# Centre taps of the key and query convolutions on ScalarE, row broadcasts issued by SyncE

**Trace summary.** The page is one execution under the profiler, slowest core; times in us unless marked ns, Lnnn a source line. Parts: engine busy times, 40 slices in busy tenths (PEclk is TensorE's granted clock), DMA queues, the critical chain, the costliest instruction groups (busy, mean ns, idle before and its releaser), DMA issues.

```text
span 852.3 us, 18212 instructions; the slowest of 8 cores (845.8 to 852.3 us)
## 1 busy us (share of the span) xinstructions
PE 777.9 (91%) x5996; PEld 727.6 (85%) x5996; DVE 536.5 (63%) x969; ACT 376.6 (44%) x672; POOL 521.8 (61%) x622
## 2 busy tenths in 40 slices
PE   4698997889999998999999998998998988999995
PEld 3688897889899988988899988988998868888884
DVE  3588847993352668148641667148567788788875
ACT  4687634424232433225432334225435555555553
POOL 1025466899545556158434556158357769999995
PEclk9789998999999999999999999999999979999998
DMA  8884433337753355423742256423365675777760
GB/s 255 281 281 158 142 125 126 123 148 201 85 125 63 99 89 136 26 76 124 100 86 55 99 95 138 26 75 124 134 187 190 208 247 180 252 228 256 232 216 26
DMA packets 34827, 123.99 MB, mean 145 GB/s; under 512 B 4544, under 2 KB 4704, under 8 KB 34736
## 3 DMA queue, kind: packets, MB, share of 16 engines
q1 hardware_dynamic: 32480, 116.63, 40.9%
q0 software_dynamic: 2256, 6.20, 10.7%
HBM read 122.26 MB, written 0.56 MB: 144 GB/s over the span
## 4 chain that ended last, share of the span: by engine, by line
PE 48%; POOL 20%; DVE 13%; issue 9%; DMA 5%; ACT 4%; DVEq 1%; SPq 0%; ACTq 0%; POOLq 0%
POOL f_lo L1571 14%; PE ps L453 13%; PE ps L455 12%; PE ps L454 12%; DMA w_raw<-in_wts 5%; POOL w_lo L1571 5%; PE ps L606 4%; ACT w_hi L781 2%; PE ps L491 1%; PE ps L492 1%; PE ps L590 1%; DVE w_lo L1065 1%; PE ps L596 1%; DVE g_b L1141 1%; DVE k_t L1188 1%
## 5 line engine op out<-in xcount | busy, mean ns | idle before, releaser
L1571 POOL TENSOR_TENSOR w_lo<-w_raw,w_hi 128x256 fp32r<-128x256 f32 x360 | 332.4, 957 | 188.3 <-ACT w_hi L781 187.9
L453 PE MATMUL ps<-h_hi,w_hi 128*128 128x256 f32 (+2 forms) x664 | 211.1, 318 | 11.8 <-POOL w_lo L1571 9.4
L454 PE MATMUL ps<-h_lo,w_hi 128*128 128x256 f32 (+2 forms) x664 | 206.4, 311 | 0.0
L455 PE MATMUL ps<-h_hi,w_lo 128*128 128x256 f32 (+2 forms) x664 | 206.3, 311 | 0.0
L781 ACT CAST w_hi<-w_raw 128x1024 fp32r<-128x1024 f32 x145 | 150.9, 1046 | 67.2 <-DMA w_raw<-in_wts 38.1
L453 PEld LDWEIGHTS ps<-h_hi,w_hi 128*128 128x128 f32 x664 | 128.0, 193 | 19.8 <-issue 13.5
L455 PEld LDWEIGHTS ps<-h_hi,w_lo 128*128 128x128 f32 x664 | 128.4, 193 | 6.4
L454 PEld LDWEIGHTS ps<-h_lo,w_hi 128*128 128x128 f32 x664 | 128.2, 193 | 6.0
L1065 DVE TENSOR_TENSOR w_lo<-w_raw,w_hi 128x1024 fp32r<-128x1024 f32 x55 | 71.8, 1306 | 77.1 <-ACT w_hi L781 75.1
L453 PE MATMUL ps<-w_hi,h_hi 128*128 128x256 f32 x320 | 90.6, 283 | 5.1 <-POOL w_lo L1571 4.6
L454 PE MATMUL ps<-w_lo,h_hi 128*128 128x256 f32 x320 | 90.0, 281 | 0.0
(11 more groups left out here) (275 smaller groups left out, 1726.1 us busy)
## 6 DMA issues: line engine op xcount, KB each, us to landing
w_raw<-in_wts SPq DMA_DIRECT2D x179, 512.0 KB, 4.3
f_raw<-in_wts SPq DMA_DIRECT2D x32, 512.0 KB, 4.7
x_in<-in_x SPq DMA_DIRECT2D x4, 512.0 KB, 8.5
x_in<-in_x SPq DMA_DIRECT2D x1, 2048.0 KB, 12.9
m_bc<-m_rows POOLq DMA_DIRECT2D x16, 128.0 KB, 8.5
a_bc<-a_rows POOLq DMA_DIRECT2D x16, 128.0 KB, 10.5
x_in<-in_ctx SPq DMA_DIRECT2D x1, 1024.0 KB, 7.4
x_win<-in_x POOLq DMA_DIRECT2D x1, 1024.0 KB, 10.7
```

What stands on the lines that cost most here:

```text
L453: mm(dst, s_hi, m_hi, start=first, stop=False)
L454: mm(dst, s_hi, m_lo, start=False, stop=False)
L455: return mm(dst, s_lo, m_hi, start=False, stop=last)
L1571: ins = gp.tensor_tensor(slots(n)[1][:, part], raw(n)[:, part], slots(n)[0][:, part].bitcast(F32), ALU.subtract)
```

**Timings so far.**

| what | before |
|---|---|
| median time | 854.68 us |
| the profiled execution: own time, span | 853.93 us, 852.3 us |
| TensorE matmuls, busy share | 91% |
| VectorE, ScalarE, GpSimd, busy share | 63%, 44%, 61% |
| chain that ended last, by engine | PE 48%, POOL 20%, DVE 13%, issue 9%, DMA 5%, ACT 4% |
| broadcasts `m_bc`, `a_bc`, issued by POOL | 16 and 16 of 128 KB, 8.5 and 10.5 us to landing |

**Computes.**

```python
def _conv1d_w3(x, w, b):
    xp = jnp.pad(x, ((0, 0), (1, 1), (0, 0)))
    return xp[:, :-2] * w[0] + xp[:, 1:-1] * w[1] + xp[:, 2:] * w[2] + b

def _mlstm_prep(p, qk_w, qk_b, g_b):
    qk = jax.nn.silu(_conv1d_w3(p[..., OFF_Q:OFF_V], qk_w, qk_b))
    ...
# per chunk, in both directions:
    w = jnp.exp(dmat - m_t[..., None])
    a_inter = jnp.exp(inter - m_t)
    s = jnp.einsum('bhtd,bhsd->bhts', qc, kc) * w
    num = (a_inter[..., None] * jnp.einsum('bhed,bhtd->bhte', c_mat, qc)
           + jnp.einsum('bhts,bhse->bhte', s, vc))
```

**Patch.** ScalarE makes the centre tap with weight and bias: of the context keys from PSUM, of the latent keys from the copy in `k_raw`, and of the query from PSUM. VectorE adds the two side taps. The broadcasts are issued by SyncE, between its weight loads, behind the same semaphore counts.

```diff
+BROADCAST = {TILE["late", g, 2 - g % 2]: g for g in range(H)}
...
+        def tap_of(at, j):
+            w, b = QKW + 2 * KT * at + j, QKB + j
+            return par[:, w:w + 1], par[:, b:b + 1]
...
@@ ScalarE, key, part 2
-                        nc.scalar.copy(kc_raw[:, 1:1 + TC], bank(e, TC)).then_inc(freed[e % RING], 1)
+                        nc.scalar.copy(kc_raw[:, 1:1 + TC], bank(e, TC))
+                        need(act, turned, 3 * g)
+                        need(act, s_full, g)
+                        weight, bias = tap_of(1, KT + g)
+                        fn(k_t[:, T:TA], bank(e, TC), ACT.Identity, scale=weight, bias=bias).then_inc(freed[e % RING], 1)
+                        for q in range(2):
+                            act.wait_ge(*drained(e - 1 - q))
+                        fn(rows4(k_t[:, 0:T]), k_raw[:, :, 1:1 + GRID], ACT.Identity, scale=weight,
+                           bias=bias).then_inc(kmid_ready, 1)
@@ ScalarE, query
                     src = bank(e, WCOLS)
+                    need(act, q_ready, g)
+                    weight, bias = tap_of(1, g)
+                    fn(q_c[:, :], src[:, LAT:LAT + WIN], ACT.Identity, scale=weight, bias=bias).then_inc(qmid_ready, 1)
@@ VectorE
+            def side_taps(dst, taps, j, ready=None):
+                for at in (0, 2):
+                    ins = vec.scalar_tensor_tensor(out=dst, in0=taps(at), scalar=tap_of(at, j)[0], in1=dst, op0=ALU.mult,
+                                                   op1=ALU.add)
+                    if at == 2 and ready:
+                        ins.then_inc(ready, 1)
+                    else:
+                        chain.step(ins)
...
-                    need(dve, turned, 3 * g)
-                    need(dve, s_full, g)
-                    conv3(k_t[:, T:TA], lambda k: kc_raw[:, k:k + TC], kw, p_(QKB + KT + g))
-                    conv3(rows4(k_t[:, 0:T]), lambda k: k_raw[:, :, k:k + GRID], kw, p_(QKB + KT + g), kconv_ready)
+                    dve.wait_ge(kmid_ready, g + 1)
+                    side_taps(k_t[:, T:TA], lambda k: kc_raw[:, k:k + TC], KT + g)
+                    side_taps(rows4(k_t[:, 0:T]), lambda k: k_raw[:, :, k:k + GRID], KT + g, kconv_ready)
...
-                    conv3(rows4(q_c[:, :]), lambda k: q_raw[:, :, k:k + GRID], lambda k: p_(QKW + 2 * KT * k + g),
-                          p_(QKB + g), qconv_ready)
+                    dve.wait_ge(qmid_ready, g + 1)
+                    side_taps(rows4(q_c[:, :]), lambda k: q_raw[:, :, k:k + GRID], g, qconv_ready)
@@ GpSimd
-                if name == "turn" and g < H - 1:
-                    pool.wait_ge(expo_ready, 2 * g + 2)
-                    pool.wait_ge(qs_ready, 2 * g + 2)
-                    broadcast_rows(g + 1)
...
-            pool.wait_ge(rows_out, 64)
             pool.wait_ge(row_turned, 1)
-            broadcast_rows(0)
@@ SyncE
+            def broadcast_rows(g):
+                if g == 0:
+                    sp.wait_ge(rows_out, 64)
+                    sp.wait_ge(row_turned, 1)
+                else:
+                    sp.wait_ge(expo_ready, 2 * g)
+                    sp.wait_ge(qs_ready, 2 * g)
+                for d in range(2):
+                    sp.dma_start(m_bc[:, d, :], m_rows[d, g:g + 1, :].broadcast_to([P, WIN])).then_inc(bc_in, 16)
+                    sp.dma_start(a_bc[:, d, :], a_rows[d, g:g + 1, :].broadcast_to([P, WIN])).then_inc(bc_in, 16)
...
             for n in range(N_ALL):
                 weight_load(n)
+                if n in BROADCAST:
+                    broadcast_rows(BROADCAST[n])
```

More of the change, by code:

```diff
@@ L357, in layer @@
             "cx_done zhi_ready zlo_ready br_hi_ready br_lo_ready mix_ready mg_hi_ready mg_lo_ready")
-        kconv_ready, tanhk_ready, k_ready, qconv_ready, tanhq_ready, q_ready = sems(
-            "kconv_ready tanhk_ready k_ready qconv_ready tanhq_ready q_ready")
+        kmid_ready, kconv_ready, tanhk_ready, k_ready, qmid_ready, qconv_ready, tanhq_ready, q_ready = sems(
+            "kmid_ready kconv_ready tanhk_ready k_ready qmid_ready qconv_ready tanhq_ready q_ready")
         turned, tok_ready, s_full, expo_ready, wexp_ready, pt_ready, qs_ready, vw_ready = sems(
@@ L1350, in _ @@
                                                      edges(lo, hi, side), ALU.mult))
-                    need(dve, turned, 3 * g)
-                    need(dve, s_full, g)
-                    def kw(tap):
-                        return p_(QKW + 2 * KT * tap + KT + g)
-                    conv3(k_t[:, T:TA], lambda k: kc_raw[:, k:k + TC], kw, p_(QKB + KT + g))
-                    conv3(rows4(k_t[:, 0:T]), lambda k: k_raw[:, :, k:k + GRID], kw, p_(QKB + KT + g), kconv_ready)
+                    dve.wait_ge(kmid_ready, g + 1)
+                    side_taps(k_t[:, T:TA], lambda k: kc_raw[:, k:k + TC], KT + g)
+                    side_taps(rows4(k_t[:, 0:T]), lambda k: k_raw[:, :, k:k + GRID], KT + g, kconv_ready)
                 elif kind == "q":
@@ L1616, in _ @@
                 gp.dma_start(a_rows[d], w_a[32 * d:32 * d + H, :]).then_inc(rows_out, 16)
[L1618 to L1621, removed]
             def step(s):
                 name, g = s
-                if name == "turn" and g < H - 1:
-                    pool.wait_ge(expo_ready, 2 * g + 2)
-                    pool.wait_ge(qs_ready, 2 * g + 2)
-                    broadcast_rows(g + 1)
-                elif name == "norm":
+                if name == "norm":
                     pool.wait_ge(ss_ready, g + 1)
```

**After the run.** The kernel now needs 1.7% more time.

The changed kernel took 870.31 us (median of 4 runs, 868.07 to 871.05) beside 855.07 us for the kernel before on the same chip; the ratio is 1.017, with a 95% interval of 1.014 to 1.020. It is 15 us slower, where 851.9 us with a range of 848 to 856 had been forecast. The profiled execution took 868.07 us, with a span of 866.4 us. In the runs told further down the cores of one die often showed a lower granted clock, whatever the kernel, so spans are compared there on cores 4 to 7, in the executions in which their clock was undisturbed.

The account below looks back on a forecast made before the run. TensorE was taken to set the pace, its short idles each hanging on another engine. From 854.7 us, 4.8 us less on even heads and 2 us more on odd heads gave 851.9 us, range 848.0 to 856.0.

Parts of the forecast that it names:

- the even heads gain: Heads 2, 4 and 6: new taps nearly free on idle ScalarE, VectorE reaches the norm over 2 us sooner; 4.8 us less.
- TensorE's two waits for VectorE: Around an even head: 1.3 us for the previous head's norm, 0.7 us for the modulation columns; first and most of second go.
- the sum: Whole kernel: 854.7 us, less 4.8 on even heads, plus 2 on odd heads, gives 851.9 us.
- the broadcasts are neutral: Row broadcasts moved to SyncE: no TensorE wait is put down to them, no weight load is due meanwhile; no change.
- ScalarE's two key taps push the weight casts by 1.4 us: Odd heads: the two key taps make ScalarE's two weight casts, the second awaited by GpSimd, about 1.4 us later.
- half to three quarters of this comes back: Odd heads: GpSimd speeds up with two VectorE taps gone; about 0.5 us TensorE wait left on each of four, 2 us more.
- The way to slower that was named: Four odd heads lose 1.4 us in full (5.6 us), even heads return only 1.3 us each (3.9 us): 856.4 us; slower 0.18.

**Why the prediction was wrong.**

The kernel became 15 us slower where 2.8 us less was forecast. The main cause, shown by undoing its two halves: on head 0 and on each odd head ScalarE's two key taps stood ahead of the weight casts, and VectorE's long taps slowed the last two of the eight subtractions (128x256 each, four to a tile) by which GpSimd makes the low parts of two weight tiles. So one tile was late: on heads 3 and 5 TensorE waited for it 3.6 us in place of 0.2, on head 1 3.6 in place of 0.6, on head 0 4.8 in place of 1.8. Its clock was then at 1.2 in place of 2.4 GHz for 3.4 us, on head 1 for 6.8. With the weight casts put back ahead of the key taps and VectorE's long taps held until GpSimd had made the two low parts, the wait was 0.5 us (1.8 on head 0) and the kernel took 853.24 us beside 858.72 for the kernel before on the same chip.

On core 0 the account closes: 4.5 us more on head 0, 5.7 on head 1, 4.9 on head 3 and on head 5, 1.0 from head 7 on, and 2.0 less on each of three even heads, 15.0 us in all.

- **That the even heads gain, since ScalarE is idle there and VectorE comes sooner to the norm (4.8 us over three heads).** Right, and a little low: each even stage became 2.0 us shorter (71.1 to 69.0 us), some 6 us in all, and with the taps on ScalarE on heads 2, 4 and 6 alone the kernel was 0.6% faster than before. TensorE's two waits for VectorE (1.3 and 0.7 us) both went in full, where the sum had taken 1.6 of the 2.0 us; VectorE came to the scaling of `h_tok` 2.1 us sooner, and ScalarE's state copy came no later.
- **That the broadcasts are neutral.** Right: with them alone moved, the head stages read were those of before to 0.05 us.
- **That on odd heads ScalarE's two key taps push the weight casts by 1.4 us.** Right in kind and near in size: GpSimd started 1.58 us later.
- **That half to three quarters of this comes back, as fewer of VectorE's taps slow GpSimd, leaving 0.5 us on each of four heads.** This is the step that failed, and its sign was wrong. GpSimd does run slower beside VectorE's taps, the moved ones too: a subtraction beside the long centre tap took 1.19 us in place of 0.73. But that was the ninth. What matters is not how much VectorE runs in all but whether it runs beside the eight subtractions that TensorE needs next. Before, those eight ended just before the 128x1024 side taps began, so there was next to nothing to win back. With a shorter convolution the taps began 1.1 us sooner and the subtractions 1.6 us later, and the last two met: 1.70 us each in place of 0.91. So the step took off a part of the 1.4 us where the trace of the changed kernel added 1.8, and in place of the 0.5 us left to each odd head three of them took 4.9 to 5.7 us more. With the casts early but the taps free the wait was still 2.5 us; with the taps held but the casts late it was 1.6 us, and the span was that of before.
- **Left out: the clock.** The sum priced a wait at its own length. In the changed kernel every such wait of 3.6 us or more was followed by half clock, which cost another 1.5 to 1.6 us of TensorE's time on heads 0, 3 and 5 and 2.7 us on head 1. With a wait of 2.5 us it fell in two of three stages on one core (29.2 against 27.6 us).
- **Left out: head 0.** It was taken for neither kind. In the kernel before, ScalarE's first weight cast starts there 0.3 us behind the start of the context-key copy, as on an odd head, so the key taps push it: 4.5 us more.
- **The way to slower that was named** (1.4 us in full on four heads, 856.4 us) had the right place and stopped at the first of three terms. On head 3 the three add up: GpSimd started 1.6 us later, its eight subtractions took 1.8 us longer (8.0 in place of 6.2), which together are the 3.4 us more of wait, and the lower clock cost 1.6 us: 4.9 us, as measured.

The rule that the Trainium skill gives in "SBUF — State Buffer", section "Who interferes with whom", is that a VectorE instruction with two SBUF inputs contends with a GpSimd instruction that reads SBUF, and that the port pair which they share is an exclusive lock, so that the later one to start waits for the other. The traces agree: the long side taps read `k_raw` and `k_t`, both in SBUF, and a subtraction issued behind one took 1.70 us where it takes 0.73 us alone; on head 3 both slowed subtractions ended 0.6 us behind the end of the tap beside them. The Trainium skill's "TensorE: Matmul & The Clock Gate", Part 1, says that the throttled state is the default and activity releases it, with two levels; the trace agrees, with 0.50 and 1.00 as its levels and the lower one behind the 3.6 us of idleness.

**What to carry to other kernels.**

Work that an idle-looking engine takes on is placed by its order, not by its busy share: find what stands behind the new instruction in that engine's queue and who waits for it, in every kind of stage, for the same edit won 2 us on one kind of head and lost about 5 on most of the other. If VectorE and GpSimd share a stage, shortening VectorE's work moves its long instructions in time; look which of GpSimd's instructions they will then meet. And price a wait of TensorE of a few microseconds with the lower clock behind it.

**What the runs showed of the hardware.**

- A 128x256 subtraction on GpSimd took 0.73 us, 0.91 us when issued behind one of VectorE's 128x256 side taps of 0.77 us, 1.19 us behind the one-input 128x1024 centre tap of 1.04 us, and 1.70 us behind the 128x1024 side taps of 1.57 us.
- Whether the clock falls after a wait is not settled by the wait's length alone: behind 1.6 us it stayed up on heads 1, 3 and 5, behind 1.8 us on head 0 it fell on two of eight cores of the kernel before, behind 1.9 us on head 7 it fell on all four cores compared of the kernel with the long taps held, behind 2.5 us it fell in two stages of three on one core, behind 3.6 us it fell each time. Once down, it mostly stayed for 3.4 us, and for 6.8 us on head 1 of the changed kernel.
- Identity with scale and bias columns took 1.24 us for 128x1024 and 0.57 us for 128x256 from PSUM, where a plain copy of 128x256 took 0.38 us: the taps cost ScalarE 19 us over eight heads, and VectorE's busy time fell by 12 us.
